# Cache attention: one of four key units of a sequence on TensorE and ScalarE

**Profile.** One profiled execution on the slowest core, in us unless ns is written; L12 is line 12 of the kernel. 1 busy time (PEld: TensorE's weight loads), 2 busy tenths in 40 slices (PEclk: granted clock), 3 DMA queues, 4 the chain that ended last, 5 costly groups with the idle time before them and its releaser, 6 DMA issues.

```text
span 1179.6 us, 14918 instructions
## 1 busy us (share of the span) xinstructions
PE 1001.9 (85%) x5754; PEld 589.6 (50%) x5754; DVE 500.4 (42%) x910; ACT 289.8 (25%) x495; POOL 36.3 (3%) x53
## 2 busy tenths in 40 slices
PE   2899798999999998799967656588879999999994
PEld 1597584733333344589843334247656333333443
DVE  0433637311111112747759997935374111111125
ACT  1243225311111111453221122134153111111111
POOL 2000003000000000000000000000040000000000
PEclk9699799899999998799977777777888999999997
DMA  9965836199999999752779987984621999999940
GB/s 317 387 249 180 320 144 227 59 414 427 428 429 428 429 428 390 268 214 84 269 277 430 407 332 273 343 298 147 244 109 69 430 428 428 428 428 429 427 207 37
DMA packets 62224, 361.67 MB, mean 307 GB/s; under 512 B 4754, under 2 KB 4947, under 8 KB 45396
## 3 DMA queue, kind: packets, MB, share of 16 engines
q1 hardware_dynamic: 60900, 357.27, 75.8%
q0 software_dynamic: 1264, 3.59, 0.9%
HBM read 357.57 MB, written 3.28 MB: 306 GB/s over the span
## 4 chain that ended last, share of the span: by engine, by line
PE 59%; DVE 18%; DMA 12%; SPq 4%; ACT 3%; issue 3%; DVEq 0%; ACTq 0%
PE gu L658 17%; PE pj L414 15%; PE gu L670 7%; DMA wring<-in_moe_w_up 7%; PE pj L688 4%; DVE reg L2087 4%; DVE wring L2084 4%; DMA wring<-in_ada_w 4%; PE gu L483 4%; PE tb L448 3%; PE pj L516 3%; PE tb L692 2%; SPq L1149 2%; SPq L1147 1%; PE tb L445 1%
## 5 line engine op out<-in xcount | busy, mean ns | idle before, releaser
L658 PE MATMUL gu<-wring,ws 128*64 128x512 f32 x1056 | 235.2, 598 | 3.2 <-DMA wring<-in_moe_w_up 3.2
L1950 DVE TENSOR_TENSOR tokB<-tokB,tb 128x256 f32<-128x256 f32 x33 | 13.9, 421 | 343.1 <-ACT tokB L1398 343.1
L658 PEld LDWEIGHTS gu<-wring,ws 128*64 128x64 f32 x1056 | 76.2, 137 | 158.5 <-issue 153.3
L670 PE MATMUL gu<-wring,tokB 128*64 128x512 f32 x528 | 119.2, 592 | 0.0
L1387 ACT ACTIVATE tokB<-gu 128x512 f32<-128x512 f32 x33 | 35.5, 1075 | 312.1 <-PE gu L658 312.1
L670 PEld LDWEIGHTS gu<-wring,tokB 128*64 128x64 f32 x528 | 39.3, 137 | 74.3 <-issue 74.3
L2084 DVE TENSOR_TENSOR wring<-wring,tokB 128x2048 f32<-128x2048 f32 x32 | 73.1, 2284 | 5.2 <-ACT tokB L1264 3.1
L516 PE MATMUL pj<-wring,cT 128*32 128x512 f32 x384 | 58.9, 741 | 19.1 <-DMA wring<-in_ada_w 19.1
L1264 ACT ACTIVATE reg<-pj 128x264 f32<-128x264 f32 (+1 forms) x85 | 35.8, 422 | 158.7 <-PE pj L414 90.2
L414 PE MATMUL pj<-yT_rounded,wlo 128*128 128x264 f32 x256 | 74.3, 290 | 0.0
L2087 DVE TENSOR_REDUCE reg<-wring 128x32 f32<-128x2048 f32 x32 | 73.1, 2286 | 1.1
(11 more groups left out here) (368 smaller groups left out, 1622.5 us busy)
## 6 DMA issues: line engine op xcount, KB each, us to landing
wring<-in_moe_w_gate SPq DMA_DIRECT2D x33, 2048.0 KB, 13.5
wring<-in_moe_w_up SPq DMA_DIRECT2D x33, 2048.0 KB, 17.9
wring<-in_moe_w_down SPq DMA_DIRECT2D x33, 2048.0 KB, 20.0
wring<-in_ada_w SPq DMA_DIRECT2D x24, 2048.0 KB, 13.1
wring<-in_cache_k SPq DMA_DIRECT2D x64, 512.0 KB, 5.6
wring<-in_cache_v SPq DMA_DIRECT2D x64, 512.0 KB, 6.0
wring<-in_a_w_in SPq DMA_DIRECT2D x4, 2048.0 KB, 19.9
wring<-in_a_w_out SPq DMA_DIRECT2D x2, 2048.0 KB, 16.5
```

Source lines behind the costliest of these rows:

```text
L658: m = pe.matmul(gu[0][SPAN * i:SPAN * (i + 1), :], xe64[:, s // 3, k, :], both[i][:, k, :], start=(k == 0), stop=(k == C - 1))
L670: m = pe.matmul(gu[1][SPAN * h:SPAN * (h + 1), :], aT64[:, k, :], w[:, k, 512 * h:512 * (h + 1)], start=(k == 0), stop=(k == FB - 1))
```

**Old kernel.**

- median of 3 runs: 1177.98 us (1177.28 to 1179.3)
- the profiled execution, its span: 1181.51 us, 1179.6 us
- busy, of the span: TensorE 85%, VectorE 42%, ScalarE 25%
- product of a unit, VectorE: 32 times, mean 2284 ns
- sum of a unit, VectorE: 32 times, mean 2286 ns
- 640 to 670 us: VectorE 29.45 of 30 us, TensorE 21.27, ScalarE 5.65, 429 GB/s, granted clock 0.70
- 670 to 700 us: VectorE 29.45 of 30 us, TensorE 21.81, ScalarE 5.78, 345 GB/s, granted clock 0.77

**Task.**

```
s_past = jnp.einsum('bqhcd,bshcd->bhcqs', q, k_past, preferred_element_type=jnp.float32) * scale
s_new = jnp.einsum('bqhcd,bshcd->bhcqs', q, k_new, preferred_element_type=jnp.float32) * scale
w = diff_combine(jnp.concatenate([s_past, s_new], axis=-1), lam).astype(v_new.dtype)
return (jnp.einsum('bhqs,bshe->bqhe', w[..., :P], v_past)
        + jnp.einsum('bhqs,bshe->bqhe', w[..., P:], v_new))
```

**Patch.** In steps 2 to 7 the first unit of a sequence's keys no longer goes through VectorE. TensorE turns it, 16 blocks of 128 x 128 in four groups, ScalarE copies each group out of PSUM into two buffers kT, and TensorE multiplies the turned keys by the query, whose two parts stand in separate columns with zeros in the rest. ScalarE copies the scores to where VectorE's stand. TensorE's `key_max_rows` moves ahead of the first half of the values. VectorE's three units are spread over the step anew, and `key_sum` stands between the product and the sum of the last. The first slot of keys is only refilled when it is turned as well, and `largest` waits for the new scores.

```diff
@@ -284,6 +284,8 @@
         flatY = yT[:, :, :].rearrange("p c t -> p (c t)")
         pex = flatY[:, 0:D].rearrange("p (j c s) -> p j c s", j=2, c=2)
         sW = mrows[:, :].rearrange("p (i g x) -> p i g x", i=4, g=NPG)
+        kT = flatY[:, D:2 * D].rearrange("p (b n) -> p b n", b=2)
+        qhalf = stack[:, 1:3, :, :].rearrange("p j i e -> p (j i e)").rearrange("p (h c b) -> p h c b", c=2, b=NB)
         diag = wsT[:, 0:4, :]
         pwT = wsT[:, 4:7, :]
         cuts = ((0, 0), (1, 0), (1, 1))
@@ -887,6 +889,36 @@
                                       start=(s % 4 == 0 and k == 0), stop=(s % 4 == 3 and k == 1), skip_group_check=True)
                 m.then_inc(values_used, 1)
 
+            key_groups = {}
+
+            def turn_keys(s, i):
+
+                slot, count = cache_slot("k", s, 0)
+                if i == 0:
+                    pe.wait_ge(slot_in[slot], at["cache_loads"][slot] + 16 * count)
+                k = banks[0] % width[0]
+                banks[0] += 1
+
+                pe.wait_ge(pj_evac, g.value(width[0] - 1))
+                for c in range(4):
+                    m = pe.transpose(pj[k][:, c * P:(c + 1) * P], wring[:, slot, (4 * i + c) * P:(4 * i + c + 1) * P], ident)
+                m.then_inc(pj_done, 1)
+                g.add()
+                key_groups[i] = g.n
+                at[f"keys_turned{s}"] = g.n
+
+            def score_keys(s, g_):
+
+                pe.wait_ge(pj_evac, g.n)
+                k = banks[0] % width[0]
+                banks[0] += 1
+                for h in range(H):
+                    m = pe.matmul(pj[k][:, 2 * h:2 * h + 2], kT[:, h // 4, (h % 4) * P:(h % 4 + 1) * P], qhalf[:, h, :, s],
+                                  start=True, stop=True)
+                m.then_inc(pj_done, 1)
+                g.add()
+                at[f"keys_scored{s}"] = g.n
+
             project(0, "kv", True)
             project(1, "kv", False)
             at["k"] = g.n
@@ -926,6 +958,7 @@
             width[0] = 2
 
             for s in range(2, NB + 2):
+                shared = s < NB
                 if s + 1 < NB:
                     spread(s + 1)
                 if s <= NB:
@@ -934,15 +967,26 @@
                 operand()
                 if s <= NB:
                     key_max(s - 1)
+                if shared:
+                    turn_keys(s, 0)
+                    turn_keys(s, 1)
                 weights(s - 2)
+                if s <= NB:
+                    key_max_rows()
                 values(s - 2, 0)
                 head(s - 2)
+                if shared:
+                    score_keys(s, 0)
+                    turn_keys(s, 2)
                 if s <= NB:
-                    key_max_rows()
                     scores(s - 1)
+                if shared:
+                    turn_keys(s, 3)
                 values(s - 2, 1)
                 if s <= NB:
                     key_sum(s - 1)
+                if shared:
+                    score_keys(s, 1)
                 if s in (5, 9):
 
                     pe.wait_ge(value_rows, 2 * (s // 4))
@@ -1156,9 +1200,15 @@
                 return values_used, 2 * seq + k + 1
 
             sp.wait_ge(table_in, 16)
+            turned_too = {}
+
             def half(kind, seq, k):
 
                 s, _ = cache_slot(kind, seq, k)
+                if s in turned_too:
+                    sp.wait_ge(pj_done, at[f"keys_turned{turned_too.pop(s)}"])
+                if kind == "k" and k == 0 and seq >= 2:
+                    turned_too[s] = seq
                 pages(keys if kind == "k" else vals, seq, k, s, *free[s])
                 free[s] = used(kind, seq, k)
 
@@ -1176,6 +1226,8 @@
             for kind, seq in LOADS[4:]:
                 for k in range(2):
                     half(kind, seq, k)
+            for s in turned_too:
+                sp.wait_ge(pj_done, at[f"keys_turned{turned_too[s]}"])
             for n, s in enumerate((0, 1)):
                 load(s, columns("b_w_o", n, 0))
             for n, s in ((8, 3), (9, 4), (10, 5), (11, 2)):
@@ -1513,17 +1565,32 @@
             exps(0)
             diagonals(0)
             width[0] = 2
+            def keys_out(i):
+
+                evac(kT[:, i % 2, :], n=512)
+
             for s in range(2, NB + 2):
+                shared = s < NB
                 if s + 1 < NB:
                     spread(s + 1)
+                if shared:
+                    keys_out(0)
+                    keys_out(1)
                 head(s - 2)
+                if shared:
+                    evac(sS[:, s, 0, :], n=16)
+                    keys_out(2)
                 if s == NB:
 
                     act.wait_ge(head_out, NB - 1)
                     act.activation(heads_sq[:, 0:NB - 1], heads[:, 0:NB - 1], ACT.Square).then_inc(head_sq, 1)
                 if s <= NB:
                     key_exp(s - 1)
+                    if shared:
+                        keys_out(3)
                     exps(s - 1)
+                    if shared:
+                        evac(sS[:, s, 1, :], n=16)
                     diagonals(s - 1)
                 if s == NB + 1:
                     act.wait_ge(head_out, NB)
@@ -2058,6 +2125,10 @@
                 link(dve.tensor_tensor(x, x, part, ALU.add))
 
             rope_sample(cqT[:, :, TP:T])
+            link(dve.memset(qhalf, 0.0))
+            for c in range(2):
+                rows_ = slice(HD * c, HD * (c + 1))
+                dve.tensor_copy(qhalf[rows_, :, c, :], cqT[rows_, :, TP:T])
             link(dve.tensor_copy(qhl[:, :, 0:NB], cqT[:, :, TP:T]))
             ready(dve.tensor_tensor(qhl[:, :, 32:40], cqT[:, :, TP:T], qhl[:, :, 0:NB].bitcast(F32), ALU.subtract))
 
@@ -2071,27 +2142,34 @@
                 dve.tensor_tensor(q, q, bank[:, 0, :], ALU.add)
                 empty(dve.tensor_tensor(k, k, bank[:, 1, :], ALU.add))
 
-            def scores(s, k, q):
+            def products(s, k, q):
 
                 slot, count = cache_slot("k", s, k)
-                if q == 0:
-                    if k == 0:
-
-                        dve.wait_ge(pj_evac, at[f"spread{s}"])
+                if (k, q) in ((0, 0), (0, int(s >= 2))):
+                    dve.wait_ge(pj_evac, at[f"spread{s}"])
+                if (k, q) in ((0, 0), (0, int(s >= 2)), (1, 0)):
                     dve.wait_ge(slot_in[slot], at["cache_loads"][slot] + 16 * count)
-
-                keys = wring[:, slot, q * 2 * D:(q + 1) * 2 * D]
-                link(dve.tensor_tensor(keys.rearrange("p (g n) -> p g n", g=2), keys.rearrange("p (g n) -> p g n", g=2),
-                                       qbc[:, s % 2:s % 2 + 1, :].to_broadcast([P, 2, D]), ALU.mult))
+                keys = wring[:, slot, q * 2 * D:(q + 1) * 2 * D].rearrange("p (g n) -> p g n", g=2)
+                link(dve.tensor_tensor(keys, keys, qbc[:, s % 2:s % 2 + 1, :].to_broadcast([P, 2, D]), ALU.mult))
+
+            def sums(s, k, q):
+
+                slot, _ = cache_slot("k", s, k)
                 g0 = 4 * k + 2 * q
                 i = dve.tensor_reduce(sS[:, s, g0:g0 + 2, :].rearrange("p g x -> p (g x)").unsqueeze(2),
-                                      keys.rearrange("p (x d) -> p x d", d=HD), AX.X, ALU.add)
+                                      wring[:, slot, q * 2 * D:(q + 1) * 2 * D].rearrange("p (x d) -> p x d", d=HD), AX.X, ALU.add)
                 if q == 1:
                     i.then_inc(keys_used, 1)
 
+            def scores(s, k, q):
+                products(s, k, q)
+                sums(s, k, q)
+
             def largest(s):
 
                 dve.wait_ge(keys_used, 2 * (s + 1))
+                if s >= 2:
+                    dve.wait_ge(pj_evac, at[f"keys_scored{s}"])
                 ready(dve.tensor_reduce(smx[:, 16 * s:16 * s + 16].unsqueeze(2),
                                         sS[:, s].rearrange("p g x -> p x g"), AX.X, ALU.max))
 
@@ -2157,29 +2235,35 @@
             dve.wait_ge(pool_own, 4)
             for s in range(1, NB + 2):
                 m = s - 1
-                if s < NB:
+                if s == 1:
                     scores(s, 0, 0)
-                if s == 1:
                     mod_rows(1, 5)
+                elif s < NB:
+                    scores(s, 0, 1)
                 if s <= NB:
                     rope(m)
                     key_max()
                 if s == 1:
                     tile_split()
-                if s < NB:
                     scores(s, 0, 1)
+                elif s < NB:
+                    scores(s, 1, 0)
                 if s <= NB:
                     key_exp(m)
-                if s < NB:
+                if s == 1:
                     scores(s, 1, 0)
                 if s <= NB:
                     row_max(m)
                 if s == 1:
                     mod_rows(1, 6)
-                if s <= NB:
                     key_sum(m)
-                if s < NB:
                     scores(s, 1, 1)
+                elif s < NB:
+                    products(s, 1, 1)
```

(4 more changed lines are left out.)

**Estimate beforehand.** VectorE set the pace in steps 3 to 7, but its saving would be lost waiting for TensorE's prompt scores: five steps cost 2 to 4.5 us, query copies 0.5, clock perhaps gives back 1, so 1181 us, range 1173 to 1189.

**After the run.** Change in run time: +1.2%.

The changed kernel took 1190.63 us (median of 5 runs, 1187.97 to 1200.77), the kernel before 1177.98 us. The ratio is 1.0125, with a 95% interval of 1.0077 to 1.0173: slower by 1.25%, and clear of the noise. The profiled execution is one of the two longest, 1197.95 us with a span of 1195.8 us.

A forecast was written before the change was run, and what follows sets the result against it.

The forecast's parts named there:

- the saved unit: VectorE's product and reduction, 2.29 us each, removed in steps 2 to 7; predicted lost in a wait of over 5 us.
- the scores end at 17.1 to 17.6 us: Prompt scores on TensorE, timed into a step; VectorE ready at 11.9, making the step 24.8 to 25.3 us, 0.4 to 0.9 longer.
- the time from the values to the end of the scores, 7.3 us: TensorE stretch read from the kernel before (667.42 to 674.72); without the insertions it put the scores' end near 14.7 us.
- the unchanged tail of 7.1 us: Rest of a step after the row maximum, read from the kernel before (680.8 to 687.93) and added as unchanged.
- the sum: The prediction's step length: scores' end at 17.1 to 17.6, row maximum's second half 0.6, tail 7.1, giving 24.8 to 25.3 us.
- a busier TensorE would hold the high clock longer: TensorE, given more work, may keep the high clock longer and give back 1 us.
- The move of the small product: TensorE's key maximum product ahead of the values: key maximum ends 6.9 us into the step, TensorE answers at about 7.1.
- step 2 takes nothing: End of step 2 in the cache loop is set by the next keys landing, so no time is added there.
- turned banks and scoring groups: New TensorE work per step: two scoring groups, 3.9 us, and four turned banks, 2.2 to 3.6 us.
- The query copies ahead of the loop: Copies of the query before the cache loop, predicted to add about 0.5 us.

**Why the prediction was wrong.**

The prediction was 1181 us, in a range of 1173 to 1189; measured were 1190.6 us. The direction and the mechanism held: the saved unit was lost in a wait for TensorE. The size of a term did not. In the traces the loop ends 11.6 us later (778.43 against 766.88): 8.9 of them arise in steps 3 to 7, 1.7 in step 2 and 1.0 ahead of it. The prediction had 2 to 4.5, nothing and 0.5 for these, less 1 us given back by the clock.

**The main cause.** VectorE gave up six units, 27.4 us, and waited 38.1 us at the row maximum for the prompt scores of TensorE, so the loop grew by 10.6 us. The scores came late because of what the change put ahead of them. With the scoring group and one turned bank moved behind the prompt scores, and all the work still there, the kernel took 1167.9 us instead of 1190.6. With only the small product for the key maximum put back behind the head it took 1180.5 us. The two do not add up: the loop is 18.8 us shorter with the first, 8.7 with the second, and 17.7 with both (1170.1 us). With the new work of TensorE left out and that product put back too, it took 1157.5 us: that is what VectorE's saving was worth by itself.

**That the saved unit would be lost in the wait for the prompt scores: right.** The prediction gave "over 5 us" of wait; the six steps show 5.2 to 7.9 us. It was said to begin 11.9 us into a step; in step 5 it began at 11.8 (707.70 less 2.62 of wait, less 693.29).

**That the scores end at 17.1 to 17.6 us and a step is 0.4 to 0.9 us longer, 2 to 4.5 us in five: this step failed.** Steps 3 to 7, from 639.11 to 766.88 us before and from 641.77 to 778.43 after, grew by 8.9 us, one by one by 0.9, 1.8, 1.0, 1.6 and 3.6. (Step 5 has other work at its end and took 30.6 us before and 31.5 after, not the 24.4 us that the prediction gave for all five; the difference is not touched by that.) The term that was mis-sized is the time from the values to the end of the scores, 7.3 us, which was taken from one step of the kernel before, at the clock it had there (granted 1.00 over the prompt scores, 671.0 to 674.7 us). VectorE got the second half of the scores 17.6, 18.6, 17.7, 18.4 and 20.3 us into steps 3 to 7; with the row maximum's second half, the unchanged tail of 7.1 us and the other work of step 5 that is the length of the steps.

In step 3 the scores ran at the full clock, and the step came out as predicted. In the other four the granted clock fell in the scores (to 0.50 in step 4, from 1.00 to 0.56 in step 5). From TensorE's first score row to VectorE's second half it was 3.9 us in step 3 and 6.4, 5.6, 6.3 and 6.6 in steps 4 to 7, 9.4 us more in all. The steps took only 4.4 to 6.9 us more than the sum, since other terms were too long in it. Its 14.7 us for the scores without the insertions should be 14.4, as 7.1 and 7.3 make, for the 7.3 already held the small product (0.39 us at 670.64 in the kernel before). TensorE answered at 6.9 us and not at 7.1, and the scoring group held it for 1.7 us (703.14 to 704.85) and not for 1.95. The values took 3.46 and 3.57 us in steps 3 and 7 and 1.92 to 1.93 in the other three, where the sum had 2.43 each time. So that step 3 came out as predicted is in part luck: its values took 1.0 us more than in the sum, and the terms just named made up for most of it.

What the engine had done before the fall in step 5: values, head, eight matmuls with two moving columns and four transposes, without a pause. The Trainium skill, "TensorE: Matmul & The Clock Gate", section "Part 1: The HAM clock gate", says that "the default state is throttled, and activity releases the throttle". The trace agrees for the low clock behind idle time (without the new work TensorE stood idle for 3.02 us, and the values behind it took 3.64 us at a granted clock of 0.50), and not for this fall, around which the engine was busy for 7.70 of 7.70 us; the measurement decides.

**That a busier TensorE would hold the high clock longer and give back 1 us: half wrong.** At the step's start it did: right behind the turned banks the weight products of the prompt took 1.50 us in step 5, in place of 2.93 before (1.78 to 2.61 us in the other four). But that time was off the path, as TensorE then idled 2.06 us for the key maximum. On the path the scores lost 9.4 us to the clock, and the values, against the 2.43 us of the sum, gained 1.5 in three steps and lost 2.2 in two.

**The move of the small product** was taken as given in the sum, and its price was not set apart. Put back alone it takes 11.1 us off the 38.1 of wait, less than the scoring group and the turned bank, whose move behind the scores takes off 26.3. Without the new work it is nearly all: VectorE then still waited 19.5 us, and the kernel took 1172.0 us; with the product put back as well, 1.9 us and 1157.5 us. In the kernel before the same move costs nothing (1177.2 us), because VectorE's fourth unit hid it, in one step by 0.01 us.

**That step 2 takes nothing, since the next keys' landing ends it: half right.** The landing ends it, but from the maximum ahead of it to the start of step 3 it went from 26.6 to 28.3 us, 1.7 us for which the sum had nothing. Why the keys landed later in the step is not settled: with the new work left out and the product put back, the same stretch took 27.6 us. That the pages bound this step is shown by the run without new work and with the product put back, in which VectorE waited 7.03 us for them at its end.

**That turned banks and scoring groups cost 3.9 us and 2.2 to 3.6 us a step: right.** A scoring group took 1.84 to 1.93 us, eight transposes at a step's start 1.80 to 1.94, and four transposes 0.64 us at a granted clock of 1.00 and 1.06 us behind its fall. The same page of the Trainium skill, section "Part 4: PE-mode transpose", says that the result goes to PSUM and has to be copied from there, and that the full clock does not engage for a transpose. The trace agrees with the first (a copy of 0.60 us by ScalarE behind each group) and not with the second as to speed, as the two lengths show.

**The query copies ahead of the loop, 0.5 us: about right.** The stretch from the last modulation rows to the low part of the query grew from 1.67 to 2.33 us, by 0.66. The maximum that closes step 1 comes 1.0 us later (613.46 against 612.47 us).

**Open.** Why the clock falls under full work: that the transposes and the narrow matmuls bring it about is only a guess, as no run took one of them away by itself; and with the scoring group and the turned bank behind the prompt scores the granted clock was 1.00 over 6.50 us of full work that held the same pieces. And the pause of 1.65 us in the last stage of the profiled execution, and the half clock behind it, 4.3 us together, has no cause in these traces.

**What to carry to other kernels.**

Work that is moved off a busy engine lands somewhere in the in-order queue of another. Ask what stands behind it there, and how soon the relieved engine now comes to wait for that: the faster it gets, the earlier it needs its answers. Queue first what the critical engine waits for, and put new work behind it; here that order alone was worth 23 us by the medians (1190.6 and 1167.9). An order that is free before a change may be what limits it after: look at how much room it leaves, and not only at the time.

**What the runs showed of the hardware that was not expected.**

TensorE was granted half its clock while it had no idle time: 0.50 over 10.00 us busy of 10.00, and a mean of 0.71 over 25.00 of 25. An engine that is always busy is not thereby at full clock, and a sum that is taken from rows at the full clock needs a second one at half. The same eight matmuls of the values, with 512 moving columns each, took 1.92 us at the full clock and 3.64 us at half.
